# The first expert's gather, the hidden transposes of all experts and the order of the last expert's final chunks, changed in a mixer and mixture-of-experts kernel

**Trace summary.** One profiled execution on the slowest core, in us unless ns is written; L12 is line 12 of the kernel. 1 busy time (PEld: TensorE's weight loads), 2 busy tenths in 40 slices (PEclk: granted clock), 3 DMA queues, 4 the chain that ended last, 5 costly groups with the idle time before them and its releaser, 6 DMA issues.

```text
span 1513.1 us, 18975 instructions
## 1 busy us (share of the span) xinstructions
PE 1489.0 (98%) x7373; PEld 1239.7 (82%) x7373; DVE 1209.0 (80%) x1173; ACT 957.2 (63%) x907; POOL 60.1 (4%) x93
## 2 busy tenths in 40 slices
PE   9999999999999999999899999999999999999996
PEld 7898888888888898888788787888888888888885
DVE  6787976654556697976789899988889889889886
ACT  6357634544435357634787777777777777877774
POOL 2000000000000000001002000000000000000002
PEclk9999999999999999999999999999999999999998
DMA  8454555455545554556799999999999999999991
GB/s 337 182 178 144 201 180 182 176 193 195 185 177 197 181 187 148 189 190 256 296 370 401 410 405 363 391 373 383 379 367 388 386 378 370 350 390 380 380 375 58
DMA packets 117872, 426.31 MB, mean 282 GB/s; under 512 B 13392, under 2 KB 13568, under 8 KB 117776
## 3 DMA queue, kind: packets, MB, share of 16 engines
q1 hardware_dynamic: 111024, 402.44, 70.3%
q0 software_dynamic: 6464, 22.25, 4.2%
q10 hardware_dynamic: 288, 0.34, 0.1%
HBM read 415.01 MB, written 9.97 MB: 281 GB/s over the span
## 4 chain that ended last, share of the span: by engine, by line
PE 85%; DVE 5%; ACT 5%; issue 2%; DMA 1%; SPq 0%; DVEq 0%; ACTq 0%
PE ps L1206 29%; PE ps L750 17%; PE ps L1217 14%; PE ps L1049 8%; PE ps L740 4%; PE ps L1026 4%; PE ps L729 4%; DVE w_lo L1656 2%; PE ps L1184 1%; ACT w_hi L1286 1%; DVE w_lo L1795 1%; ACT hT_hi L1546 1%; DMA late<-dense_dram 1%; DMA prow<-y_rows,bias 1%; PE ps L708 1%
## 5 line engine op out<-in xcount | busy, mean ns | idle before, releaser
L1656 DVE TENSOR_TENSOR w_lo<-raw_m,w_hi 128x2048 fp32r<-128x2048 f32 x113 | 258.1, 2289 | 120.0 <-ACT w_hi L1286 120.0
L1286 ACT CAST w_hi<-raw_m 128x2048 fp32r<-128x2048 f32 x113 | 214.7, 1907 | 129.1 <-PE ps L750 59.2
L1795 DVE TENSOR_TENSOR w_lo<-raw_m,w_hi 128x2048 fp32r<-128x2048 f32 x99 | 226.5, 2291 | 24.4 <-ACT w_hi L1359 24.3
L1795 DVE TENSOR_TENSOR w_lo<-late,w_hi 128x2048 fp32r<-128x2048 f32 x99 | 226.4, 2290 | 22.4 <-ACT w_hi L1359 22.1
L1206 PE MATMUL ps<-w_hi,hT_hi 128*128 128x512 f32 x532 | 213.8, 402 | 1.3 <-DVE hT_lo L2184 1.3
L1206 PE MATMUL ps<-w_hi,hT_lo 128*128 128x512 f32 x532 | 208.8, 392 | 0.0
L1206 PE MATMUL ps<-w_lo,hT_hi 128*128 128x512 f32 x532 | 208.4, 392 | 0.0
L1359 ACT CAST w_hi<-raw_m 128x2048 fp32r<-128x2048 f32 x99 | 189.4, 1914 | 24.1 <-PE ps L1206 17.6
L1359 ACT CAST w_hi<-late 128x2048 fp32r<-128x2048 f32 x99 | 189.5, 1915 | 19.9 <-PE ps L1206 19.4
L750 PE MATMUL ps<-w_hi,hT_hi 128*128 128x512 f32 x464 | 183.5, 395 | 1.8 <-DVE w_lo L1656 1.8
L750 PE MATMUL ps<-w_hi,hT_lo 128*128 128x512 f32 x464 | 181.1, 390 | 0.0
(11 more groups left out here) (378 smaller groups left out, 2633.4 us busy)
## 6 DMA issues: line engine op xcount, KB each, us to landing
late<-experts_dram SPq DMA_DIRECT2D x330, 512.0 KB, 5.7
raw_m<-dense_dram SPq DMA_DIRECT2D x226, 512.0 KB, 4.0
raw_m<-experts_dram SPq DMA_DIRECT2D x198, 512.0 KB, 5.8
bias<-b_in_dram POOLq DMA_DIRECT2D x26, 256.0 KB, 5.0
y_rows<-yrow POOLq DMA_DIRECT2D x7, 512.0 KB, 7.3
x_rows<-prow POOLq DMA_DIRECT2D x6, 512.0 KB, 8.0
late<-x_rows POOLq DMA_DIRECT2D x6, 512.0 KB, 7.6
late<-dense_dram SPq DMA_DIRECT2D x4, 512.0 KB, 11.0
```

The costliest lines, as they stand in the source:

```text
L1286: copy(w_hi[:, g % RS, :], slot_raw(g, False)).then_inc(hi_ready, 1)
L1656: tt(w_lo[:, g % RS, :], slot_raw(g, False), w_hi[:, g % RS, :], ALU.subtract)\
L1795: tt(lo_slot(m), slot_raw(m, True), hi_slot(m), ALU.subtract).then_inc(lo_ready, 1)
```

**Old kernel.**

- time, median of 3: 1513.99 us
- profiled execution, its own time: 1515.32 us
- its span: 1513.1 us
- TensorE (PE) busy: 1489.0 us (98%)
- VectorE (DVE) busy: 1209.0 us (80%)
- ScalarE (ACT) busy: 957.2 us (63%)
- mean granted TensorE clock: 0.997
- HBM traffic over the span: 281 GB/s

**Computes.**

```python
for l in range(DEPTH):
    h = rmsnorm(x, attn_norm_g[l])
    x = x + hybrid_mixer(h, ...)
    h = rmsnorm(x, ffn_norm_g[l])
    x = x + (swiglu(h, ...) if l % 2 == 0 else moe_swiglu(h, ...))
return rmsnorm(x, final_norm_g)

def swiglu(x, w_gate, w_up, w_down):     # an expert: 1024 -> 2816 -> 1024
    return (jax.nn.silu(x @ w_gate) * (x @ w_up)) @ w_down
```

**Patch.**

- Hidden transposes: slice i - 1's are issued in the middle of chunk "gu" (i, c = 0), and not just ahead of it; the first and the last slice's stand at their own places.
- Last expert: the final slice's two "gu" chunks come ahead of the down product of two slices back. Its last two down products are crossed: first half of both, then second half of both.
- VectorE: the low part of the chunk three ahead is taken behind the hidden product at slices 0 and 10, and behind `yT_lo` of the last slice.
- First gather: the low pass of each bank directly follows its high pass.
- Rows fetched back: three buffers for the four fetches, each with a semaphore; the additions come one slice earlier.
- The third weight chunk of the kernel is loaded, split and used in two halves. (VectorE's half of this is like ScalarE's below, and left out.)
- The last additions to `xt` are in another order.

```diff
@@ -126,6 +126,9 @@
                 MS.append((e, kind, i, c))
+    LAST = [(E - 1, "gu", NF - 1, 0), (E - 1, "gu", NF - 1, 1), (E - 1, "dn", NF - 3, 0)]
+    assert sorted(MS[-5:-2]) == sorted(LAST)
+    MS[-5:-2] = LAST
     NM = E * FFC
@@ -133,8 +136,10 @@
-    def next_hidden(kind, i, c):
-        return i + 1 if kind == "dn" and i + 1 < NF else 0 if (kind, i, c) == ("gu", 1, 0) else None
+    def next_hidden(e, kind, i, c):
+        if (kind, c) == ("gu", 0) and i:
+            return i - 1
+        return NF - 1 if (kind, i) == ("dn", NF - 3 if e == E - 1 else NF - 2) else None
 
@@ -312,6 +317,10 @@
+        def picked(j):
+
+            return prow[:, :] if j == 2 else xs[:, j % 2 if j < 2 else 0, :]
+
         def sel(t, x):
@@ -491,7 +501,8 @@
                     c = slice(h * CK // 2, (h + 1) * CK // 2)
-                    sp.dma_start(slot_raw(g, False)[:, c], dense_d[g, h]).then_inc(raw_in[g % RM], 16)
+                    sp.dma_start(slot_raw(g, False)[:, c], dense_d[g, h])\
+                        .then_inc(half_in if (g, h) == (RM - 1, 0) else raw_in[g % RM], 16)
 
@@ -653,14 +664,16 @@
                 pool.dma_start(y_rows[e * P:(e + 1) * P, :], yrow[:, :]).then_inc(y_out, 16)
+            b, k = FILL[(0, E - 2), "gather", 3]
+            pool.wait_ge(full[b], k + 1)
             pool.wait_ge(zero_in, 16)
...
             for j in range(2 * NT):
-                if j:
-                    pool.wait_ge(rows_added, j)
-                pool.indirect_dma_start(out=prow[:, :], out_offset=None, in_=y_rows,
+                if j == 3:
+                    pool.wait_ge(rows_added, 1)
+                pool.indirect_dma_start(out=picked(j), out_offset=None, in_=y_rows,
                                         in_offset=bass.IndirectOffsetOnAxis(ap=row_u[:, j:j + 1], axis=0))\
-                    .then_inc(rows_in, 16)
+                    .then_inc(rows_in[j], 16)
 
@@ -718,7 +731,10 @@
                         await_drained(l, left, i)
-                pe.wait_ge(lo_ready, n + 1)
+                if n == RM - 1:
+                    pe.wait_ge(piece_lo, KT - 1)
+                else:
+                    pe.wait_ge(lo_ready, n + 1)
                 if name in FEATURE_MAJOR:
@@ -746,6 +762,8 @@
                             k = 4 * c + kk
+                            if (n, t, kk) == (RM - 1, 0, 2):
+                                pe.wait_ge(lo_ready, n + 1)
                             for pa, (a, r) in enumerate(for_3):
@@ -1154,12 +1172,9 @@
                     part(q, 0)
-                    if not first:
-                        part(q, 1)
-                if first:
-                    for q in range(4):
+                    if first:
                         pe.wait_ge(xl_ready, NT * (q // 2 + 1))
-                        part(q, 1)
+                    part(q, 1)
 
@@ -1202,6 +1217,8 @@
                             k = 4 * c + kk
+                            if kk == 2 and c == 0 and i > 1:
+                                rows_hidden_T(l, x, i - 1)
                             for pa, (a, r) in enumerate(for_3):
@@ -1209,27 +1226,35 @@
                     else:
-                        y = 2 * ((i + x) % 2)
+
+                        def down(n, h, kk):
+                            j, b = MS[n][2], FILL[l, "acc", h][0]
+                            for pa, (a, r) in enumerate(for_3):
+                                ins = mm(ps[:, b, :], yT[a][:, 2 * ((j + x) % 2) + kk, 0:P],
+                                         (hi_slot, lo_slot)[r](n)[:, kk * D + h * W:kk * D + (h + 1) * W],
+                                         start=(j == 0 and kk == 0 and pa == 0),
+                                         stop=(j == NF - 1 and kk == 1 and pa == 2))
+                            return ins
+
                         for h in range(2):
-                            b = claim(l, "acc", h) if i == 0 else FILL[l, "acc", h][0]
-                            for kk in range(2):
-                                for pa, (a, r) in enumerate(for_3):
-                                    ins = mm(ps[:, b, :], yT[a][:, y + kk, 0:P],
-                                             w[r][:, kk * D + h * W:kk * D + (h + 1) * W],
-                                             start=(i == 0 and kk == 0 and pa == 0),
-                                             stop=(i == NF - 1 and kk == 1 and pa == 2))
+                            if i == 0:
+                                claim(l, "acc", h)
+                            if m == NM - 1 and h:
+                                down(m - 1, 1, 1).then_inc(w_used, 1)
+                            down(m, h, 0)
+                            if m == NM - 2 and h:
+                                break
+                            ins = down(m, h, 1)
                             if i == NF - 1:
                                 done(ins, l, "acc", h)
-                            if h == 0 and (e, i) == (E - 1, NF - 2):
-                                rows_hidden_T(l, x, NF - 1)
-                    if USED[MOE_BASE + pas * NM + m][0] == "w":
+                    if USED[MOE_BASE + pas * NM + m][0] == "w" and m != NM - 2:
                         ins.then_inc(w_used, 1)
...
                         scatter(pas, e - 1, i - 1)
-                    ih = next_hidden(kind, i, c)
-                    if ih is not None and (e, ih) != (E - 1, NF - 1):
+                    ih = next_hidden(e, kind, i, c)
+                    if ih in (0, NF - 1):
                         rows_hidden_T(l, x, ih)
@@ -1280,7 +1305,16 @@
                     g = nsplit[0]
-                    act.wait_ge(raw_in[g % RM], 32 * (g // RM + (g % RM > 1)))
+                    if g == RM - 1:
+                        c = slice(0, CK // 2)
+                        act.wait_ge(half_in, 16)
+                        copy(w_hi[:, g, c], slot_raw(g, False)[:, c]).then_inc(piece_hi, 1)
+                        c = slice(CK // 2, CK)
+                        act.wait_ge(raw_in[g], 16)
+                        copy(w_hi[:, g, c], slot_raw(g, False)[:, c]).then_inc(hi_ready, 1)
+                        nsplit[0] += 1
+                        continue
+                    act.wait_ge(raw_in[g % RM], 32 * (g // RM + (g % RM > 1)) - 16 * (g % RM == RM - 1))
                     if g >= RS:
@@ -2140,11 +2183,11 @@
-                dve.wait_ge(rows_in, 16 * (j + 1))
+                dve.wait_ge(rows_in[j], 16)
                 if j:
...
                 r = xt[:, j // 2, :]
-                stt(r, prow[:, :], row_gate[:, j:j + 1], r, ALU.mult, ALU.add).then_inc(rows_added, 1)
+                stt(r, picked(j), row_gate[:, j:j + 1], r, ALU.mult, ALU.add).then_inc(rows_added, 1)
 
@@ -2212,13 +2255,17 @@
                         many = dve.value_load(cnt_i[0:1, 0:1], min_val=0, max_val=T)
-                    late_split = e > 0 and (kind, i, c) == ("gu", 0, 1)
+                    ih = next_hidden(e, kind, i, c)
+                    last_hidden = ih == NF - 1
+                    late_split = (kind, c) == ("gu", 1) and i in (0, NF - 1) or last_hidden
                     if ends_pair(e, kind, i):
...
                         for h in range(2):
+                            if h and e == E - 1:
+                                add_half(pas, e, 0, 0)
                             b = await_full(l, "acc", h)
@@ -2231,12 +2278,12 @@
                         if late_split:
-                            split_moe(pas, m + 3)
+                            if m + 3 < NM:
+                                split_moe(pas, m + 3)
                         if e and i == 1 and not by_rows(pas, e - 1):
...
                         add_rows(pas, e - 1, 1)
-                    ih = next_hidden(kind, i, c)
                     if ih is not None:
@@ -2244,12 +2291,14 @@
                            yT_hi[:, r, 0:P], ALU.subtract).then_inc(drained[b], 1)
+                    if last_hidden and m + 3 < NM:
+                        split_moe(pas, m + 3)
                     if pas == 0 and (e, kind, i) == (0, "dn", 4):
...
                         gates_of_picks()
-                    if pas == 0 and (e, kind) == (E - 1, "dn") and i in (5, 6, 7, 8):
-                        add_picked(i - 5)
+                    if pas == 0 and (e, kind) == (E - 1, "dn") and 3 < i < 8:
+                        add_picked(i - 4)
                     if (kind, i) == ("dn", 2) and not by_rows(pas, e):
@@ -2263,9 +2312,9 @@
                             select(pas, e + 1)
-                for h in range(2):
-                    for t in range(NT):
-                        add_half(pas, E - 1, t, h)
+                add_half(pas, E - 1, 1, 0)
+                for t in range(NT):
+                    add_half(pas, E - 1, t, 1)
                 return many
```

More of the change, by code:

```diff
@@ L166, in program @@
                 fills((pas, e - 1), f"sc{i - 1}", (6, 7))
-            if next_hidden(kind, i, c) is not None:
-                fills((pas, e), f"hT{next_hidden(kind, i, c)}", (2,))
```

(14 more changed lines are left out.)

**Predicted.** TensorE, busy 98% of the span, was taken to bound the kernel, so only waits could be won: 1.8 + 1.3 + 2.1 + 1.6 + 2.2 + 1.6 = 10.6 us, less 0.4, giving 1503.8 us, range 1501.5 to 1508.0.

**After the run.** About level: a run takes 0.33% less time than it did.

| | before | after |
|---|---|---|
| time, median of 20 runs each | 1514.47 us | 1509.56 us |
| ratio, with its 95% interval | | 0.9967 (0.9960 to 0.9973) |
| span of the profiled execution | 1513.1 us | 1507.7 us |
| TensorE busy | 1489.0 us | 1488.1 us |
| VectorE busy | 1209.0 us | 1206.3 us |

A forecast was written before the change was run, and what follows sets the result against it.

The forecast's parts named there:

- The wait for the fetched rows: Last expert: TensorE's 2.1 us wait, while VectorE stood 2.28 us for a fetched row block, goes with fetches ahead.
- slow clock: Last expert, behind that idle time: granted clock 0.56 for 3.7 us, costing another 1.6 us, to be won back.
- lost slack: Steady slices: low part comes near 1473.5, 0.8 us left; partly eaten where VectorE adds picked rows; 0.4 us taken off.
- The other waits for the hidden product: Of 2.6 us, 2.2 won: transposes move half a chunk (1.36 us) later, first expert's split steps behind the product.
- The low part of the third chunk: Third weight chunk: TensorE's 1.8 us wait for its low part goes, split in halves with the second half hidden.
- The first gather: First gather: 1.3 us wait for gathered low parts goes; interleaved, its first bank is full 1.5 us earlier.
- The ends of pairs: Three waits for the transposed low part at pairs' ends, 1.6 us together, go because the split steps back there too.
- The tail keeps its length: Behind the last matmul: crossing brings the first half early, but the second half's ScalarE, VectorE, TensorE chain stays; no gain.
- The way to the other side: VectorE's queue a microsecond late in most slices, some 80 waits 0.2 us or more: 1518 us or more; slower 0.03.

**Why the prediction was wrong.**

The direction was right, and the size was not: 10.2 us were forecast and 4.9 came. The main cause of the measured outcome: four parts of the change take waits away, above all the fetches ahead of the rows added in the last expert, and the rest of the change, which moves transposes, chunks and additions about, gives part of it back. The four parts are the third chunk in halves, the first gather with its low passes directly behind the high ones, the low parts of weights taken later by VectorE, and the fetches ahead. With the four parts alone the kernel took 1507.37 us, with the whole change 1509.32 us in the same rounds, and the kernel before 1513.55 us. Most of what was missing, 3.3 us, is in the first two experts: the waits for the hidden product there did not go, they became waits for the transposed low part of the same size (0.83 to 0.88 us, 1.57 to 1.75 us).

**The wait for the fetched rows (forecast 2.1 us of waiting and 1.6 us of slow clock, less 0.4 for lost slack): mechanism right, the 0.4 too small.** With the fetches ahead alone the last expert fell from 85.52 to 81.59 us, and the clock stayed at full in the place where 0.56 had been granted. In the whole change the same stretch took 83.36 us. So 1.8 us of this gain were lost, where the forecast took off 0.4. The larger piece comes with a new wait of 0.94 us that the forecast had not looked for: the last gate and up chunks now come directly behind slice 9's, so slice 9's transposes are issued 6 matmuls (1.36 us) after the product they need, without a down product (2.7 us) between. From 1451 to 1484 us VectorE is busy 32.97 of 33.00 us and is not in time. With the last expert's order put back, this stretch fell by 1.1 us. Most of the other 0.7 us can be read from the traces up to the start of slice 7's down product, where that order does not act yet. From the last expert's first down product to there it is 59.24 us with the four parts alone, 59.49 us with the additions one slice earlier and the transposes in their old place, and 59.74 us in the whole change. So the earlier additions cost 0.25 us there and the transposes' later place as much.

**The other waits for the hidden product (forecast 2.2 us of 2.6 won): this step failed.** These waits stand in the first two experts, and two reasons were given: the transposes move half a chunk later, and in the first expert VectorE takes the low part of a weight chunk behind the hidden product and not ahead of it. Both times the transposes found the product ready, and the down product then waited for the transposed low part instead. In the second expert, by the move of the transposes, 1.57 us of waiting for the product became 1.75 us of waiting for the low part. In the first expert 0.83 became 0.88, and the transposes that waited there, slice 0's, had not moved at all: with all transposes as before and the low parts of weights taken later it is 0.88 us too. TensorE before, after, and with the four parts alone, and VectorE after:

```profile
751.75 0.44 PE L1184 MATMUL ps<-ident,ytok 128*128 128x128 f32 x2 [0.83 <-DVE ytok L2232]
```

```profile
751.80 0.50 PE L1233 MATMUL ps<-w_hi,yT_hi 128*128 128x512 f32 x1 [0.88 <-DVE yT_lo L2292]
```

```profile
752.12 0.50 PE L1226 MATMUL ps<-w_hi,yT_hi 128*128 128x512 f32 x1 [0.88 <-DVE yT_lo L2281]
```

```profile
746.59 0.41 DVE L2279 TENSOR_TENSOR ytok<-ytok,ps 128x256 f32<-128x256 f32 x1
746.92 4.49 DVE L1838 TENSOR_TENSOR w_lo<-late,w_hi 128x2048 fp32r<-128x2048 f32 x2
751.33 0.42 DVE L2292 TENSOR_TENSOR yT_lo<-ps,yT_hi 128x256 fp32r<-128x256 f32 x1
```

The work that was put behind the product (`ytok`) now stands ahead of `yT_lo`: VectorE goes from one into the other without a pause. The stretch from the first expert to the second's first down product and the one from there to its last took 0.38 and 0.20 us more than before, although a wait of 0.55 us at a pair's end is gone from the second. The wait in the second expert comes from ScalarE: two table loads of 1.28 us and two short activations kept it from casting weights for 2.93 us, and VectorE stood idle 3.34 us behind it. With the exponential that needs them replaced by a copy, and so no table load there, the second stretch fell by 2.1 us. In these runs a delay of the engines that feed the chain was not won back by where in the chain TensorE waits. With the transposes back in their old place the second expert's wait was 1.57 us for the product again, and the two stretches were 0.8 us shorter in sum. (The Trainium skill, ScalarE: Activation LUTs, section "What ACT_TABLE_LOAD costs", puts a load at about 1283 ns and a switch with its drain at about 2.66 us. The trace agrees with the load at 1.28 us; two switches within 2.93 us show no such drain here.)

**The low part of the third chunk (1.8 us): right.** The wait is gone, and the third chunk's matmuls start 1.3 to 2.1 us earlier (at 16.90 to 17.76 us in the six profiles of kernels that have the halves, 19.04 before). In four of these six a wait of 0.3 to 0.5 us for the low part of a later chunk stands near 32 us instead, and the first gather, at 737.11 us before, starts 1.3 to 2.0 us earlier.

**The first gather (1.3 us for its low passes): right.** From the first gather matmul to the first expert 5.41 us became 4.13.

**The ends of pairs (behind the second, fourth and sixth expert, 1.6 us of waits for the transposed low part): right.** The three waits of 0.55 us are gone, and the stretch that holds two of them, from the second expert's last down product to the last expert's first, fell from 481.27 to 480.03 us. With the four parts alone, all transposes as before, it takes 480.12 us, and with the fetches ahead alone 481.27. So this is the doing of VectorE's order, the low part of a later chunk behind `yT_lo`, as forecast.

**The tail keeps its length: right, for a reason that was missed.** The forecast was that crossing the halves wins nothing, since the second half's chain stays. From the last down matmul to the last scaling of `xn` it is 6.56 us before and 6.52 after. Crossed halves do win 0.63 us, but the addition that was put ahead of the second half's low part costs as much: without the crossing the tail was 7.15 us, and with both as before 6.56. The end of the span came 0.4 us later than that, in the landing of the last stores, which differs as much between runs of the same code.

**The way to the other side, VectorE a microsecond late in most slices and each of some 80 waits 0.2 us or more, did not happen.** The trace after lists three waits for the transposed low part, all in the first two experts, and experts three to seven are no slower.

In sum: the span of the profiled execution fell by 5.4 us, 4.8 less than the 10.2 forecast. The first two experts account for 3.3 of that (2.2 and 0.5 us of waits forecast there, and 0.6 us lost), the last expert for 1.1 (3.3 forecast, 2.16 measured), and the landing of the last stores for 0.4.

**What to carry to other kernels.**

A wait is better priced by what made its releaser late than by where it stands: here the engine in front of the chain had lost 3 us, and a consumer that asked later met the same delay one step on. Take away what made the late engine late and the wait goes for good: fetching the rows ahead won 3.9 us in the last expert, and leaving out the table loads 2.1 us in the second. And where an engine is busy all the time, an operation put ahead of another one delays that other, so a new order has to be counted from that engine's queue, slice by slice.

**What the runs showed of the hardware.**

Of the waits looked at, only the longest was followed by the slow clock. After 2.13 us of waiting in the last expert, before the change, the granted clock was 0.56 over 3.70 us and most matmuls there started 0.43 us apart in place of 0.227, which is the 1.2 GHz level. The 24 matmuls behind the wait took 7.16 us in place of 5.55, so it cost 1.6 us more than itself. After waits of 0.94, 1.57, 1.75, 1.84 and 1.88 us in these runs the spacing was back at 0.23 us after one or two matmuls. These runs do not show that the length of the wait alone makes the difference. (The Trainium skill, TensorE: Matmul & The Clock Gate, section "Wait — 56ns, not 53.3ns?", gives 426.7 ns between starts of 512 columns at 1.2 GHz, which the trace shows, and 215.7 ns at 2.4 GHz; here, with a weight load for each matmul, it is 227 ns, and the measurement decides.)

The traces repeat far better than the times. Between kernels with the same code in a stretch, the stretches of the experts agreed within about 0.1 us, while single times of one kernel differed by 4 us. Effects of 0.5 us on 1510 could be told by position, and not by the median.
